# Order of GpSimd's sums in a state-space output stage, and top-k rounds written out

**Trace summary.** One profiled execution on the slowest core, in us unless ns is written; L12 is line 12 of the kernel. 1 busy time (PEld: TensorE's weight loads), 2 busy tenths in 40 slices (PEclk: granted clock), 3 DMA queues, 4 the chain that ended last, 5 costly groups with the idle time before them and its releaser, 6 DMA issues. The chain is left out here.

```text
span 4078.8 us, 60288 instructions
## 1 busy us (share of the span) xinstructions
PE 3562.2 (87%) x23151; PEld 3036.7 (74%) x23151; DVE 1507.5 (37%) x2352; ACT 1214.9 (30%) x1971; POOL 1198.4 (29%) x767
## 2 busy tenths in 40 slices
PE   5999999775999999968999997787997199999996
PEld 3488888662899999957989993565554189999995
DVE  2256565427211111215014438666442721111122
ACT  2134444321222332224222220454222022233222
POOL 0100000100444555523110017677000044455542
PEclk8999999986999999988999998898998599999998
DMA  7110000136688887853222238644442278887885
GB/s 292 50 34 10 9 10 3 52 138 265 232 298 296 295 281 270 296 205 111 76 71 77 76 126 358 243 173 158 172 165 99 98 246 296 297 292 272 284 296 193
DMA packets 336634, 735.79 MB, mean 180 GB/s; under 512 B 24733, under 2 KB 82546, under 8 KB 317746
## 3 DMA queue, kind: packets, MB, share of 16 engines
q1 hardware_dynamic: 300160, 630.60, 42.6%
q0 software_dynamic: 25504, 73.15, 6.2%
q10 hardware_dynamic: 10898, 31.07, 2.0%
HBM read 635.78 MB, written 98.99 MB: 180 GB/s over the span
## 5 line engine op out<-in xcount | busy, mean ns | idle before, releaser
L1526 POOL TENSOR_TENSOR moe_wd_lo<-moe_wd,moe_wd_hi 128x2048 fp32r<-128x2048 f32 x128 | 575.6, 4531 | 13.6 <-ACT moe_wd_hi L1624 12.9
L1585 PE MATMUL banks<-moe_xT,mix_wg 128*128 128x144 f32 x4096 | 522.5, 288 | 3.3 <-ACT moe_xT L1618 3.3
L1585 PEld LDWEIGHTS banks<-moe_xT,mix_wg 128*128 128x128 f32 x4096 | 515.0, 191 | 6.8 <-issue 4.1
L1585 PE MATMUL banks<-moe_xT,mix_wu 128*128 128x144 f32 x4096 | 517.4, 286 | 0.0
L1585 PEld LDWEIGHTS banks<-moe_xT,mix_wu 128*128 128x128 f32 x4096 | 508.2, 190 | 0.0
L1684 DVE TENSOR_TENSOR moe_hid_p<-moe_sg,banks 128x96 f32<-128x96 f32 (+1 forms) x96 | 23.3, 243 | 885.1 <-ACT moe_sg L1640 885.1
L1516 POOL DMA_INDIRECT res<-moe_sg,moe_id_s x32 | 51.8, 1620 | 709.9 <-DVE moe_sg L1702 709.9
L1624 ACT CAST moe_wd_hi<-moe_wd 128x2048 fp32r<-128x2048 f32 x128 | 236.5, 1896 | 35.6 <-DMA moe_wd<-in_moe_w_down 35.3
L97 PE MATMUL banks<-moe_wd_hi,moe_hid_hi 128*128 128x512 f32 x512 | 205.8, 402 | 0.0
L98 PE MATMUL banks<-moe_wd_lo,moe_hid_hi 128*128 128x512 f32 x512 | 202.5, 395 | 0.0
L99 PE MATMUL banks<-moe_wd_hi,moe_hid_lo 128*128 128x512 f32 x512 | 202.5, 395 | 0.0
(11 more groups left out here) (421 smaller groups left out, 7457.5 us busy)
## 6 DMA issues: line engine op xcount, KB each, us to landing
mix_wg<-in_moe_w_gate SPq DMA_DIRECT2D x64, 2048.0 KB, 8.0
mix_wu<-in_moe_w_up SPq DMA_DIRECT2D x64, 2048.0 KB, 12.9
moe_wd<-in_moe_w_down SPq DMA_DIRECT2D x64, 2048.0 KB, 14.9
d_hin<-states_h ACTq DMA_DIRECT2D x18, 1024.0 KB, 8.7
ssd_hin<-d_hin SPq DMA_DIRECT2D x18, 1024.0 KB, 7.9
topk_m_w<-in_w_mod SPq DMA_DIRECT2D x16, 1024.0 KB, 8.8
wo_whole<-in_w_mod SPq DMA_DIRECT2D x12, 1024.0 KB, 7.1
room<-d_xs SPq DMA_DIRECT2D x10, 1024.0 KB, 9.6
```

Source lines behind the costliest of these rows:

```text
L1526: pool.tensor_tensor(wd_lo[:, half, ks], wd[:, half, ks], wd_hi[:, half, ks].bitcast(F32), ALU.subtract).then_inc(dlo_ok, 1)
L1585: last = pe.matmul(PS[:, bank, CAP * (f - a):CAP * (f - a + 1)], w[:, f // 4, k, P * (f % 4):P * (f % 4) + P], xT[:, k, :], start=(k == 0) ...
```

**Old kernel.**

- time, median of 3 runs: 4082.41 us (4077.9 to 4084.98)
- profiled execution, its own time: 4080.38 us
- its span in the profile: 4078.8 us
- mean granted TensorE clock (1 is full speed): 0.931
- busy: TensorE (PE): 3562.2 us, 87%
- busy: VectorE (DVE): 1507.5 us, 37%
- busy: ScalarE (ACT): 1214.9 us, 30%
- busy: GpSimd (POOL): 1198.4 us, 29%
- the 144 selects of the outputs (L2462), from 2582.8 us on: 152.4 us, 1096 ns each

**Task.**

```python
# outputs of the scan, per chunk of 128 tokens, per direction
seg = a_cs[:, :, :, None] - a_cs[:, :, None, :]
decay = jnp.exp(jnp.where(lower[:, :, None, None], seg, -jnp.inf))
w = cb[..., None] * decay * dtc[:, :, None]
y_diag = jnp.einsum('bcijgr,bcjgrp->bcigrp', w, xc)
y_off = jnp.einsum('bcqgn,bcgrpn->bcqgrp', cc, h_in) * jnp.exp(a_cs)[..., None]
y = (y_diag + y_off).reshape(bsz, l, h, p)
...
y = y_f + flip(y_b) + d_skip.astype(jnp.float32)[:, None] * x.astype(jnp.float32)

# choice of tokens, before the experts
aff = jax.nn.softmax((t @ w_router).astype(jnp.float32), axis=-1)
gates, idx = lax.top_k(aff.T, cap)
```

**Modification.** In the outputs, GpSimd runs the first direction's selects of group k+2, then the sum of group k-1, then the second direction's selects; the sum of a chunk's last group follows at the chunk's end. In the choice, the loop over rounds is written out at build time, maximum and index write straight into the lists (the index list gets all 144 columns), and the cast of the indices to float is done once for all, followed by a wait.

```diff
--- before.py
+++ after.py
@@ -1353,14 +1353,13 @@
 
 
     with Stage(nc, f"topk{layer}") as st:
-        best = st.sb("best", [NE, 8])
-        at = st.sb("at", [NE, 8], U32)
+        at = st.sb("at", [NE, CAP], U32)
         vals = st.sb("vals", [NE, CAP])
         rows = st.sb("rows", [NE, CAP])
 
         rows_p = st.sb("rows_p", [NE, KD, CAP_P])
         vals_p = st.sb("vals_p", [NE, KD, CAP_P])
-        chain, picked, tp, out = st.sem("chain"), st.sem("picked"), st.sem("tp"), st.sem("out")
+        chain, cast, picked, tp, out = st.sem("chain"), st.sem("cast"), st.sem("picked"), st.sem("tp"), st.sem("out")
         PS = g.PS
         mod = Modulation(st, g, io, layer + 1, [0, 1]) if layer + 1 < DEPTH else None
         with nc.Block(no_gpsimd_drain=True) as block:
@@ -1381,21 +1380,22 @@
             def _(dve):
                 def rounds(values, first, count, before):
 
-                    with dve.Fori(0, count) as i:
-                        steps = Steps(dve, chain, i, 5, before)
-                        steps.did(dve.max(best[:], values))
-                        wait_alone(dve, chain, steps.base + 1)
-                        steps.did(dve.max_index(at[:], best[:], values))
-                        steps.did(dve.tensor_copy(vals[:, bass.ds(first + i * 8, 8)], best[:]))
-                        wait_alone(dve, chain, steps.base + 2)
-                        steps.did(dve.match_replace(values, best[:], values, -1.0))
-                        steps.did(dve.tensor_copy(rows[:, bass.ds(first + i * 8, 8)], at[:]))
+                    steps = Steps(dve, chain, before=before)
+                    for i in range(count):
+                        best, found = (t[:, first + 8 * i:first + 8 * i + 8] for t in (vals, at))
+                        steps.did(dve.max(best, values))
+                        wait_alone(dve, chain, steps.base + 3 * i + 1)
+                        steps.did(dve.max_index(found, best, values))
+                        wait_alone(dve, chain, steps.base + 3 * i + 2)
+                        steps.did(dve.match_replace(values, best, values, -1.0))
                         steps.settle()
                 rounds(g.aff[:, SEQ:T], 0, CAP_S // 8, 0)
                 if mod:
                     mod.vector(dve, 0)
-                rounds(g.aff[:, 0:SEQ], CAP_S, CAP_P // 8, 5 * CAP_S // 8)
-
+                rounds(g.aff[:, 0:SEQ], CAP_S, CAP_P // 8, 3 * CAP_S // 8)
+
+                dve.tensor_copy(rows[:], at[:]).then_inc(cast, 1)
+                dve.wait_ge(cast, 1)
                 for k in range(KD):
                     dve.tensor_scalar(rows_p[:, k], rows[:, CAP_S:CAP], float(KD), float(k), ALU.mult, ALU.add).then_inc(picked, 1)
                 dve.tensor_copy(vals_p[:], vals[:, CAP_S:CAP].unsqueeze(1).to_broadcast([NE, KD, CAP_P])).then_inc(picked, 1)
@@ -2450,9 +2450,9 @@
                     for part, da in enumerate((da_hi, da_lo)):
                         pool.tensor_copy(step[:, u, :, part], da[:, :, bass.ds(n, 1), :].squeeze(2).bitcast(F32)).then_inc(step_ok, 1)
 
-                def build(n, u, k, first=False):
+                def build(n, u, k, first=False, dirs=(0, 1)):
                     pool.wait_ge(step_ok, 2 * n + 2)
-                    for d in range(2):
+                    for d in dirs:
                         c = 8 * n + 2 * k + d
                         if not first:
 
@@ -2483,11 +2483,17 @@
                         if k == 1 and more:
                             pool.wait_ge(seg_ok, 8 * n + 6)
                             steps(n + 1, 1 - u)
-                        if k + 2 < SG:
-                            build(n, u, k + 2)
-                        elif more:
-                            build(n + 1, 1 - u, k - 2)
-                        finish(n, u, k)
+                        def exponents(*dirs):
+                            if k + 2 < SG:
+                                build(n, u, k + 2, dirs=dirs)
+                            elif more:
+                                build(n + 1, 1 - u, k - 2, dirs=dirs)
+
+                        exponents(0)
+                        if k:
+                            finish(n, u, k - 1)
+                        exponents(1)
+                    finish(n, u, SG - 1)
                 chunks(pool, body)
 
             @block.scalar
```

**Predicted.** It took no engine as full in the outputs, a loop of waits closing there, and VectorE alone in the choice; 23 us plus 12 to 13 us, together 36, gave 4082 - 36 = 4046 us, 8 times in 10 within 4029 to 4062.

**Outcome.** The kernel now needs 1.0% less time.

| | before | after |
|---|---|---|
| time, median | 4082.8 us (4077.9 to 4084.98, 4 runs) | 4042.15 us (4041.04 to 4043.34, 4 runs) |
| span of the profiled execution | 4078.8 us | 4041.7 us |
| outputs: start of the first select to start of the last sum | 252.5 us | 227.9 us |
| choice, layer 0: start of the first maximum to start of the last copy (L1409) | 76.6 us | 69.5 us |
| choice, layer 1: the same | 79.0 us | 68.9 us |

The ratio is 0.990 (95% interval 0.9888 to 0.9913): 40.65 us less. The three stretches lose 24.6 + 7.1 + 10.1 = 41.8 us. The two spans differ by only 37.1 us, mostly since the unchanged part ahead of the first choice took 5.6 us longer in the profile after (the first copy into the affinities, L528, starts between 941.4 and 949.4 us in the profiles of this study).

A forecast was written before the change was run, and what follows sets the result against it.

The forecast's parts named there:

- The loop: State-space outputs: starting one direction's selects (2.13 us) before GpSimd's sum shortens a two-group loop; 19 to 38 us, taken as 23.
- The bound named for the rest: Outputs: GpSimd's own work (4.26 + 1.27 us a group) and the slower loop hold the gain near the lower figure, 19 us.
- the slower loop: Outputs: of two interleaved loops, the one shortened by 2.13 us only once in four groups; 0.53 us a group, 19 us.
- The token choice: End of each choice stage, only VectorE working: rounds written out without the cast save 12 to 13 us over both layers.
- layer 0's part: Token choice in layer 0: 0.3 us less a round for 18 rounds, against 0.4 us in layer 1.
- the pause between rounds: Token choice, from the end of the replacement to the next maximum: estimated 0.15 us once written out and without the cast.
- The copy of the values: Token choice: this copy lay beside the search for the index; with one cast per layer coming back, 12 to 13 us remain.
- The way to the other side: Rounds' instructions fetched late, 1 us in each of 36, and nearly full TensorE returns the 23 us: 4105 us; slower 0.03.

**Why the prediction was right in the sum, and where its terms were off.**

The prediction was 4046 us: 23 us from the outputs and 12 to 13 us from the token choice. Measured were 4042.15 us, 40.65 us less than before; in the traces the outputs gave 24.6 us and the choice 17.2 us. Each part holds by itself: with only the sums moved the kernel took 4058.18 us and with only the rounds written out 4064.1 us (4081.45 us before, in the same series).

**The main cause**, 24.6 us in the outputs, is the new place of GpSimd's sum: it no longer holds up both directions' selects of the group three on, but the second direction's alone. GpSimd's waits for VectorE's sum fell from 46.3 us (of 230 us) to 20.1 us (of 210 us). The seven inner chunks, of four groups each, fell from 27.8 us on average to 25.0 us; the first of them took 27.4 us, the others 24.5 to 24.8 us. This took two ways, and the prediction had only the first. The second cause, 17.2 us, is the loop over the rounds of the token choice, written out.

- *The loop.* The prediction let one direction's selects (2.13 us) leave a loop that runs over two groups, 0.53 to 1.07 us a group, 19 to 38 us in all, and took 23 us. One turn of the loop stands in the timeline of the kernel before: selects, the segment products that wait for them, the products with the incoming state (L2425, which TensorE's program puts behind the segment products of the next group), VectorE, the sum, and the selects at 2710.41 us:

```profile
2697.00 4.23 POOL L2462 TENSOR_SCALAR_AFFINE_SELECT ssd_seg<-ssd_step 128x1024 fp32r<-128x1024 f32 x4
...
2701.28 1.19 PE L2405 MATMUL banks<-ssd_seg,ssd_tri 128*128 128x512 f32 x4 [0.90 <-POOL ssd_seg L2462]
...
2702.31 1.88 PE L2425 MATMUL banks<-ssd_hin,ssd_cT 128*128 128x512 f32 x4
...
2704.34 1.29 DVE L2561 TENSOR_TENSOR ssd_t<-banks,qgrow 128x512 f32<-128x512 f32 x2 [3.14 <-PE banks L2425]
...
2708.02 0.68 DVE L2569 TENSOR_TENSOR ssd_t<-banks,ssd_t 128x512 f32<-128x512 f32 x1
...
2708.79 1.27 POOL L2473 TENSOR_TENSOR ssd_y<-ssd_t 128x512 f32<-128x512 f32 x1 [2.03 <-DVE ssd_t L2569]
```

  It takes 13.4 us, 0.4 us of it copies of the next steps, for two groups; a chunk of four groups at full clock takes 26.3 us. At the same full clock a chunk is 26.3 us in the old order and 24.6 us in the new: 0.43 us a group. Over the stage the new order is worth 14.3 us (242.2 us in the old order with the clock held at 1.00, 227.9 us in the new). The mechanism was right; the term was too large by 8.7 us of the 23, and the measured 14.3 us lie below even the lower of its two figures, 19 us.
- *TensorE's clock.* Nothing in the sum stood for it. In the kernel before, inner chunks ran at a granted clock of 0.88 to 0.94, a mix of the 1.2 and 2.4 GHz levels. In its timeline of TensorE two waits of about 1 us are followed by products with the incoming state that take 3.04 us, where 1.88 us is their time at full clock:

```profile
2712.63 1.19 PE L2405 MATMUL banks<-ssd_seg,ssd_tri 128*128 128x512 f32 x4 [1.18 <-POOL ssd_seg L2462]
2714.72 1.72 PE L2405 MATMUL banks<-ssd_seg,ssd_tri 128*128 128x512 f32 x4 [0.90 <-POOL ssd_seg L2462]
2716.25 3.04 PE L2425 MATMUL banks<-ssd_hin,ssd_cT 128*128 128x512 f32 x4
```

  These products lie in the loop, so the slow stretch is paid there. After the change the inner chunks are at 1.00, and so they are in the two other kernels with just this order of the sums (the loop of the choice kept, or its copies put back); with the chunk's last sum also moved, two of the seven are at 0.93. That the clock counts by itself was shown by giving the old order two extra products without use per group: the clock rose to 1.00, every inner chunk went to 26.2 to 26.4 us, and the stage fell from 250.2 to 242.2 us though TensorE had more to do. So 8 to 10 us of the outputs' 24.6 us are the clock, as read from one execution of each kernel. They happen to fill what the loop's term lacked: that the outputs came out at 24.6 us against the 23 us forecast is luck. What starts a fall stays open. The waits for selects do not explain it by themselves: with only the rounds written out, waits of 0.79 and 0.89 us (2680 to 2683 us) are followed by the same products in 1.88 us, and three chunks at 1.00 had 8.0 us of such waits, three at 0.88 to 0.94 had 8.5 us. The Trainium skill's page "TensorE: Matmul & The Clock Gate", in "A second HAM failure mode: psum-queue depth-cycling", tells of another kernel in which TensorE idled briefly but so often between groups of matmuls that it swung between its two levels. The rows here agree in part: 21.8 us of waits for selects and 0.88 to 0.94 before, 11.0 us and 1.00 after, but also the old order's three chunks at 1.00 in spite of their waits.
- *The bound named for the rest* was GpSimd's own work and the slower loop, left at the end of each chunk. The latter is not what holds the changed kernel: with the chunk's last sum also moved the outputs did not get shorter (230.6 us), nor did the kernel (4045.68 us). TensorE's weight loads then waited for VectorE's sum of the group before, 13.5 us in 170 us, its products 7.0 us. Several limits lie close together at 24.6 us a chunk: TensorE was busy for 23.3 us, GpSimd for 22.1 us. Which of them kept the loop's term at 14.3 us, no run separated.
- *The token choice.* That nothing else covers VectorE's rounds was right, and layer 0's part was kept too: from its choice to the first select of the outputs 1560.8 us pass, before 1560.6 us. Measured were 17.2 us against 12 to 13 us. The term was mis-sized by the pause between rounds: estimated 0.15 us, measured 0.03 us, against 0.46 and 0.55 us in the loop. 16 long rounds times 0.43 us give 6.9 us of the 7.1 us in layer 0; in layer 1 a round also lost 0.07 us ahead of the search for the index, 16 times 0.60 us for 9.6 us of 10.1 us. The cause is the loop, not the copies: written out with both copies of each round put back, the choice took only 3.0 us more over both layers. The copy of the values ran beside the search for the index, as the prediction said. Why the loop cost more in layer 1 than in layer 0 stays open.
- *The way to the other side*, instructions of the written-out rounds that come late and a TensorE too full to give the gain, did not come: the pause between rounds is 0.03 us in both layers, and TensorE, busy for 23.3 of 24.6 us where it had been busy for 24.9 of 27.9 us, gave nothing back.

**What to carry to other kernels.**

Where an engine works in program order, look which of its instructions wait for the end of a loop and which only feed its start: moving half of the feeding work ahead of the wait shortened each group by 0.43 us without taking any work away. Read TensorE's granted clock per stretch before pricing such a wait: here the clock was a term of its own, 8 to 10 us of the stage's 24.6 us, that a sum over waits leaves out. A short loop over VectorE instructions of about 1.2 us that is the only work of its stage is worth writing out: here the loop itself cost about 0.35 to 0.5 us a round, the copies in it 0.09 us.

**What the runs showed of the hardware that was not expected.**

A tiny VectorE operation became six times as long in the new order without any change to it. The timeline of the kernel after: VectorE's addition of 128x32 elements (L2559) starts while GpSimd's sum runs and ends with it, at 2699.26 and 2699.21 us:

```profile
2697.94 1.27 POOL L2473 TENSOR_TENSOR ssd_y<-ssd_t 128x512 f32<-128x512 f32 x1
2698.05 1.21 DVE L2559 TENSOR_TENSOR qskips<-qskips,qskip 128x32 f32 x1
```

In the kernel before the same addition, of the same operands, took 0.19 us (the median of nine; the longest took 1.01 us, while in the kernel after all nine took 1.01 to 1.21 us):

```profile
2710.39 0.19 DVE L2553 TENSOR_TENSOR qskips<-qskips,qskip 128x32 f32 x1
```

The Trainium skill's page "SBUF — State Buffer", in "Who interferes with whom", says that a VectorE instruction with two inputs in SBUF contends with a GpSimd instruction that reads SBUF; this addition has two such inputs, GpSimd's sum reads SBUF, and the rows agree. With the product ahead of it, which grew too (median 0.19 to 0.62 us), VectorE's busy time rose from 18.6 to 20.0 us a chunk; what of this reaches the end of the kernel no run separated.

Products that nobody reads can shorten a stage: two of them per group of the old order, about 1.4 us more of TensorE's busy time a chunk, went with a clock of 1.00 in all seven inner chunks and took the stage from 250.2 to 242.2 us.
